# Scaling rows by 1/sigma on ScalarE and turning them with the PE transpose, in place of a product with a diagonal

## The edit

The eight 128x128 diagonals and their buffer are gone. ScalarE multiplies the rows themselves by 1/sigma, in place, once VectorE has written them (eight instructions of 128x256 for m, two groups of four of 128x512 for r, in each layer); `turn_pair` then always uses the PE transpose against the identity. ScalarE's piece for the m mixer moves from chunk 63 to chunk 66; those of the r mixer stay at their chunks. "The halved third norm" of the change's short description is code that both kernels have.

```diff
-        def turn_pair(view, pair, scale):
+        def turn_pair(view, pair):
...
-                    if scale is None:
-                        mm = nc.tensor.transpose(to, mine, k.ident[:, :])
-                    else:
-                        mm = matmul(k, to, mine, scale(t), True, True)
+                    mm = nc.tensor.transpose(to, mine, k.ident[:, :])
             mm.then_inc(turned, 1)
...
@@ pe_turns_m
-                        pe.wait_ge(m_diag, layer + 1)
-
-                        pe.wait_ge(m_rows_set, layer + 1)
-                    turn_pair(y, pair, lambda t: diag[:, 2 * pair + t, :])
+                        pe.wait_ge(m_scaled, layer + 1)
+                    turn_pair(y, pair)
...
@@ pe_turns_r
-                        pe.wait_ge(r_diag, layer * 2 + pair // 4 + 1)
-
-                        pe.wait_ge(r_rows_set, layer * 2 + pair // 4 + 1)
+                        pe.wait_ge(r_scaled, layer * 2 + pair // 4 + 1)
...
-                    turn_pair(rv, pair, lambda t: diag[:, 2 * (pair // 2) + t, :])
+                    turn_pair(rv, pair)
...
@@ act_heads
-                yield layer * N_CHUNKS + 63
+                yield layer * N_CHUNKS + 66
 
                 act.wait_ge(m_inverse, layer + 1)
+
+                act.wait_ge(m_rows_set, layer + 1)
                 for i in range(8):
-                    last = S.activation(diag[:, i, :], k.ident[:, :], ACT.Copy, scale=inverse[:, i:i + 1])
-                last.then_inc(m_diag, 1)
+                    mine = y[:, i % 2, i // 2 * M_DV:(i // 2 + 1) * M_DV]
+                    last = S.activation(mine, mine, ACT.Copy, scale=inverse[:, i:i + 1])
+                last.then_inc(m_scaled, 1)
...
@@ act_retention
                         act.wait_ge(r_inverse, layer * 2 + a // 2 + 1)
 
-                        act.wait_ge(turned, layer * N_TURNS + TURNS["yr"])
+                        act.wait_ge(r_rows_set, layer * 2 + a // 2 + 1)
                         for i in range(2 * a - 2, 2 * a + 2):
-                            last = S.activation(diag[:, i, :], k.ident[:, :], ACT.Copy, scale=inverse[:, i:i + 1])
-                        last.then_inc(r_diag, 1)
+                            mine = rv[:, i % 2, i // 2 * R_DV:(i // 2 + 1) * R_DV]
+                            last = S.activation(mine, mine, ACT.Copy, scale=inverse[:, i:i + 1])
+                        last.then_inc(r_scaled, 1)
```

More of the change, by code:

```diff
@@ L2283, in second_block @@
         r_scores, r_weighed, r_sums, r_set = [sem(n) for n in ("r_scores", "r_weighed", "r_sums", "r_set")]
-        m_inverse, m_rows_set, m_diag, r_inverse, r_rows_set, r_diag = [
-            sem(n) for n in ("m_inverse", "m_rows_set", "m_diag", "r_inverse", "r_rows_set", "r_diag")]
+        m_inverse, m_rows_set, m_scaled, r_inverse, r_rows_set, r_scaled = [
+            sem(n) for n in ("m_inverse", "m_rows_set", "m_scaled", "r_inverse", "r_rows_set", "r_scaled")]
         merged_set, f_high_set, f_set, pw_sums, pw_set, out_set, out_stored = [
@@ L2299, in second_block @@
             warm=[P, 1], bias_rows=[P, BIAS_ROWS, NC], wide_row=[P, D], decay=[P, H, 3 * P], cos=[P, SEQ], sin=[P, SEQ],
-            wgs_high=(gates_in, F32R), wgs_low=(gates_in, F32R), diag=[P, 8, P],
+            wgs_high=(gates_in, F32R), wgs_low=(gates_in, F32R),
             r_weight=[P, 2, 3 * P], stats=[P, 8, 2, 6], moments=[P, 8, 2], spread=[P, 8], root=[P, 8], inverse=[P, 8],
@@ L2310, in second_block @@
         ((weights_high, weights_low, hT_high, hT_low, warm, bias_rows, wide_row, decay, cos, sin, wgs_high, wgs_low,
-          diag, r_weight, stats, moments, spread, root, inverse, x_stats, x_moments, x_spread, x_root, x_inverse, gate_cols, den,
+          r_weight, stats, moments, spread, root, inverse, x_stats, x_moments, x_spread, x_root, x_inverse, gate_cols, den,
           den_inverse), (_, yrT_low), (_, a1, a2, logs, weight), (_, pw, relu), (_, rg), _) = share(
@@ L2424, in pe_norm_turns @@
             for pair in range(4):
-                turn_pair(y, pair, None)
+                turn_pair(y, pair)
         def pe_gates(pe):
@@ L2578, in pe_tail @@
                     for pair in (2 * group, 2 * group + 1):
-                        turn_pair(x, pair, None)
+                        turn_pair(x, pair)
         LHS = {"bm": ymT, "br": yrT, "ff2": f}
```

## What the kernel has to compute

```python
def head_layernorm(y, g, n_heads):
    B, S, W = y.shape
    yf = y.astype(jnp.float32).reshape(B, S, n_heads, W // n_heads)
    mu = jnp.mean(yf, axis=-1, keepdims=True)
    var = jnp.mean(jnp.square(yf - mu), axis=-1, keepdims=True)
    yn = ((yf - mu) * lax.rsqrt(var + EPS)).reshape(B, S, W)
    return yn * g.astype(jnp.float32)
...
        y_m = (jax.nn.sigmoid(mo.astype(f32)) * head_layernorm(hm, m_norm_g[i], M_HEADS)).astype(dt)
...
        y_r = (jax.nn.silu(rg.astype(f32)) * head_layernorm(hr, r_norm_g[i], R_HEADS)).astype(dt)

        merged = jax.nn.sigmoid(gm) * (y_m @ w_bm[i]) + jax.nn.sigmoid(gr) * (y_r @ w_br[i])
        x = x + merged @ w_out[i]
```

## Baseline

| | |
|---|---|
| time, median of 3 runs | 3699.07 us (3698.11 to 3701.45) |
| time of the profiled execution | 3701.42 us |
| its span in the trace | 3699.6 us |
| TensorE matmul, busy | 3260.8 us (88%) |
| VectorE, busy | 2525.6 us (68%) |
| ScalarE, busy | 1764.4 us (48%) |
| first layer of the second block, 2423 to 3062 us: TensorE busy | 628.33 of 639.00 us |
| second layer, 3062 to 3700 us: TensorE busy | 621.84 of 638.00 us |

### One profiled run, no edit

The page is one execution under the profiler, slowest core; times in us unless marked ns, Lnnn a source line. Parts: engine busy times, 40 slices in busy tenths (PEclk is TensorE's granted clock), DMA queues, the critical chain, the costliest instruction groups (busy, mean ns, idle before and its releaser), DMA issues. The chain is left out here.

```text
span 3699.6 us, 38221 instructions
## 1 busy us (share of the span) xinstructions
PE 3260.8 (88%) x12876; PEld 2039.9 (55%) x12876; DVE 2525.6 (68%) x5106; ACT 1764.4 (48%) x3833; POOL 853.9 (23%) x778
## 2 busy tenths in 40 slices
PE   6878888887898889888787878789999999999998
PEld 3454443432354434446322222279888978988896
DVE  2577778867777787657677677576665657665655
ACT  2334545444554565544444444355454545555453
POOL 0024344444433444410444444300000000000000
PEclk8989999999999999999999999999999999999999
DMA  9979999999999999973999999965655655565553
GB/s 398 371 286 418 418 419 406 419 419 416 413 398 417 419 414 417 414 270 100 411 421 421 421 420 421 394 192 168 190 182 160 186 181 164 167 185 187 159 188 131
DMA packets 280468, 1163.47 MB, mean 314 GB/s; under 512 B 31144, under 2 KB 33704, under 8 KB 175824
## 3 DMA queue, kind: packets, MB, share of 16 engines
q0 software_dynamic: 110592, 805.36, 52.7%
q1 hardware_dynamic: 169296, 355.45, 29.2%
q10 hardware_dynamic: 384, 0.23, 0.0%
HBM read 1159.79 MB, written 1.15 MB: 314 GB/s over the span
## 5 line engine op out<-in xcount | busy, mean ns | idle before, releaser
L86 PE MATMUL psum<-rows,diag 128*128 128x512 f32 x3072 | 1495.8, 623 | 313.6 <-ACT diag L2164 312.9
L2120 DVE CUSTOM_DVE_ANT_0 rows<-rows,h 128x1024 f32<-128x1024 f32 x768 | 939.3, 1224 | 497.6 <-DMA rows<-in_p_uv,place 495.7
L86 PEld LDWEIGHTS psum<-rows,diag 128*128 128x128 f32 x3072 | 562.0, 195 | 1160.3 <-ACT diag L2164 660.7
L2016 POOL DMA_INDIRECT rows<-in_p_uv,place x768 | 849.9, 1107 | 1429.4 <-PE psum L86 1130.2
L2867 DVE TENSOR_TENSOR weights_low<-landing,weights_high 128x1024 fp32r<-128x1024 f32 x400 | 487.8, 1224 | 382.5 <-ACT weights_high L2814 381.6
L2814 ACT CAST weights_high<-landing 128x1024 fp32r<-128x1024 f32 x400 | 417.9, 1049 | 561.7 <-PE psum L86 379.1
L2151 ACT ACTIVATE acted<-dots 128x1 f32<-128x1 f32 x768 | 155.2, 202 | 926.1 <-DVE dots L2120 924.4
L86 PE MATMUL psum<-weights_high,hT_high 128*128 128x512 f32 x832 | 350.9, 422 | 16.3 <-DVE h L694 6.7
L2164 ACT ACTIVATE diag<-ident,weight 128x128 f32<-128x128 f32 x768 | 308.5, 402 | 70.4 <-ACT weight L2157 0.4
L86 PE MATMUL psum<-weights_low,hT_high 128*128 128x512 f32 x832 | 325.2, 391 | 0.0
L86 PE MATMUL psum<-weights_high,hT_low 128*128 128x512 f32 x832 | 325.2, 391 | 0.0
(11 more groups left out here) (433 smaller groups left out, 3900.9 us busy)
## 6 DMA issues: line engine op xcount, KB each, us to landing
landing<-in_w_in SPq DMA_DIRECT2D x192, 512.0 KB, 3.9
landing<-in_w_ff SPq DMA_DIRECT2D x128, 512.0 KB, 4.3
landing<-in_w_mod SPq DMA_DIRECT2D x48, 1024.0 KB, 9.2
landing<-in_a_w_in SPq DMA_DIRECT2D x64, 256.0 KB, 7.5
landing<-in_w_br SPq DMA_DIRECT2D x32, 512.0 KB, 3.8
rows<-in_p_uv,place POOLq DMA_INDIRECT x768, 15.3
lat_landing<-in_b_w_in SPq DMA_DIRECT2D x48, 256.0 KB, 7.3
landing<-in_a_w_out SPq DMA_DIRECT2D x32, 256.0 KB, 7.9
```

The lines of the kernel that those rows point to most:

```text
L86: return k.nc.tensor.matmul(out, lhsT, rhs, start=first, stop=last)
L2016: k.nc.gpsimd.indirect_dma_start(rows[:, n % ROW_RING, :], None, k.given["p_uv"], bass.IndirectOffsetOnAxis(place[:, g % 4, c:c + 1], 0))\
L2120: V.tensor_tensor_reduce(u, u, token, 1.0, 0.0, ALU.mult, ALU.add, dots[:, g % 4, c:c + 1]).then_inc(dots_done, 1)
```

## Expected

TensorE was taken to set the pace, busy 53.00 of 53.00 us in the retention turns' stretch. 24 turns at 0.41 us give 9.9 us: 3699.1 less 9.9, forecast 3689.3 us, range 3686.8 to 3694.5.

## On the chip

New time over old: 0.9973, so close to no change.

| | before | after |
|---|---|---|
| time, median | 3699.25 us (3697.3 to 3701.69, 14 runs) | 3688.94 us (3686.69 to 3691.93, 14 runs) |
| span of the profiled execution | 3699.6 us | 3684.9 us (time 3686.69 us) |
| TensorE matmul records | 12876 | 12780 |
| ScalarE busy | 1764.4 us | 1769.7 us |

The ratio is 0.9973, with a 95% interval of 0.9966 to 0.9981: faster by 10.3 us, 0.27% (by the interval, 7.0 to 12.6 us). The 96 records fewer are 24 turns times four.

A forecast was written before the change was run, and what follows sets the result against it.

The forecast's parts named there:

- The price of a turn: TensorE, mixers' turns: a transposed turn has four records instead of eight, about 0.40 to 0.44 us less.
- the sum: TensorE, both layers: 12 turns a layer, 24 x 0.41 us, 9.9 us less in all.
- I expect no new wait on TensorE: TensorE at the turns: scaled rows ready in time, y with 3.6 us to spare, so no added wait.
- ScalarE's pieces: ScalarE, scaling rows: about 3.2 us for eight y rows, 2.1 us for four retention rows; some 0.8 us more each.
- similar room: Retention groups on ScalarE: rows ready before their turns with room similar to y's 3.6 us.
- The rival with 3701 us: ScalarE behind VectorE's rows: late casts and copy starve TensorE, 2 us in each of six places; slower given 0.03.

## Review

### Why the prediction was right, and where it was off

**The main cause.** TensorE's queue is full where the turns stand (in the stretch of the retention's turns it is busy for 53.00 of 53.00 us, before and after), and a float32 turn of four blocks costs it four records as a transpose where it costs eight as a product: 0.35 instead of 0.81 us to the next chunk's matmul, 0.42 us less a turn and chunk. In the two traces the stretches with the 24 turns became 9.82 us shorter, and the medians differ by 10.3 us (3699.25 to 3688.94, ratio 0.9966 to 0.9981, which is 7.0 to 12.6 us). With the rows scaled on ScalarE but turned by a product with the identity the kernel took 3700.68 us (ratio 0.9994 to 1.0012), and the stretch with a layer's twelve turns took 169.53 us, as before the change; so it is the transpose and nothing else in the change that pays.

**The price of a turn was right, and the closeness of the sum was partly luck.** The prediction put a turn at 0.40 to 0.44 us less, from the pace of the records, and summed 24 turns at 0.41 to 9.9 us (the product is 9.84, and its 3689.3 us goes by that). The y turns measured 0.42 us. The eight retention turns of a layer gave 3.51 us together, 0.44 each. At these prices the 24 turns are 10.4 us, some 0.5 us more than was summed; a wait that the prediction did not expect, below, takes 0.56 us back. The two errors cancel almost exactly in the traces' 9.82 us. The Trainium skill, in "TensorE: Matmul & The Clock Gate", Part 4 (PE-mode transpose), gives about 275 ns for one 128x128 bf16 transpose inside a kernel. The trace agrees for float32: the mixers' transposes stand at 270 to 274 ns in the records at full clock. Yet they follow one another every 0.11 us, and that is the number that counts on a full queue.

**The step that failed is "I expect no new wait on TensorE"**, by a small size: 0.28 us in each layer. A wait appeared once in each layer, in every traced kernel whose y turns were transposes, and in neither of the two whose y turns were products. The first retention product (`causal_scores` of head 0) stands in the queue behind `pe.wait_ge(turn_low, layer * N_TURNS + TURNS["yr"])`, a count that VectorE reaches only with its last `ymT_low`, the low part of the fourth y turn. By the kernel's code that product writes PSUM bank 4, which held the first y turn; the fourth is in bank 7. A lower count for this one product might remove the wait; that was not tried. TensorE's weight loads of the kernel after, and VectorE's line that ends the wait:

```profile
2643.82 0.19 PEld L86 LDWEIGHTS psum<-weights_high,hT_low 128*128 128x128 f32 x1
2644.48 0.51 PEld L86 LDWEIGHTS psum<-rraw 128*128 128x128 f32 x3 [0.47 <-DVE ymT_low L2841]
```

```profile
2643.56 0.87 DVE L2841 SCALAR_TENSOR_TENSOR ymT_low<-psum,cols,ymT_high 128x256 fp32r<-128x256 f32 x2
```

The same two of the kernel before, where the load has no idle time in front:

```profile
2649.51 0.85 PEld L86 LDWEIGHTS psum<-rraw 128*128 128x128 f32 x4
```

```profile
2648.58 0.87 DVE L2844 SCALAR_TENSOR_TENSOR ymT_low<-psum,cols,ymT_high 128x256 fp32r<-128x256 f32 x2
```

Before, VectorE ended at 2649.45 (2648.58 plus 0.87) and the load came at 2649.51: ready with 0.06 us to spare. With shorter turns TensorE arrives earlier, and VectorE's own work has not become shorter: it ends at 2644.43 and the load stands 0.47 us. What is left of that behind the product is read from the next chunk's first matmul, before and then after:

```profile
2650.96 0.47 PE L86 MATMUL psum<-weights_high,hT_high 128*128 128x512 f32 x1
```

```profile
2645.81 0.48 PE L86 MATMUL psum<-weights_high,hT_high 128*128 128x512 f32 x1
```

From the first y turn to here it is 15.74 us before (2650.96 less 2635.22) and 14.34 after (2645.81 less 2631.47): 1.40 us less, where the four y turns alone make 1.68 (4 x 0.42). So 0.28 us are lost, and nothing behind them gives these back. The wait stands in the trace of the kernel without any scaling too (0.5 us, once a layer), and not in that of the kernel with the rows scaled on ScalarE and turned by products; so it comes from the shorter turns and not from ScalarE's longer pieces. Per layer then 1.40 plus 3.51 is 4.91 us, and twice that the 9.82.

**ScalarE's pieces: right for y, too small for the retention.** The prediction had about 3.2 us for the eight y rows, and they took 3.31 and were ready 3.65 us before their turn, where it had said 3.6. It had about 2.1 us for four retention rows, taken from a copy of the same width, and they took 2.56, so each group adds 1.28 us and not 0.8. The copy read PSUM and had no scale (585 ns for one); the rows are read from SBUF and carry a per-partition scale (713 ns). The Trainium skill, "ScalarE: Activation LUTs", section "What ACT_TABLE_LOAD costs", puts an instruction of N columns at 186 ns plus 0.833 N, plus 93 for each [128,1] operand, with 93 of overlap between neighbours. An estimate worked out from these figures is 706 ns for 512 columns with one scale, 2.54 us for four in a row, and 492 ns for 256 columns. The trace agrees: 713 ns, 2.56 us and 494 ns. Which of the two differences makes the copy shorter no run here separates. The error did no harm: with all scaling left out the kernel took 3690.47 us, the change's own ratio of 0.9973. The prediction gave the retention's rows "similar room" to the 3.6 us of the y rows; they had 12.5 us before the first group's turns, and 12.3 before the second's.

**The rival with 3701 us** (casts and copies late behind VectorE's rows, at 2 us for each of six places) was right that ScalarE's pieces delay the next cast, and wrong that TensorE feels it. ScalarE never stood waiting for the rows: each scaled group begins with no idle time before it. Behind the y rows the next cast began 4.17 us after the one ahead of them, where it was 2.72 us in the kernel with the scaling left out, so it was 1.45 us late; the cast after that one was on time again. That late cast made no wait on TensorE. The casts run up to four chunks ahead of it, and the 1.67 us of idle time that usually stand before each cast take up the delay within two casts.

**TensorE's clock was not in the prediction.** From the second layer's first norm to its first y turn nothing was changed, and yet the trace after is 1.01 us shorter there (210.43 against 211.44 us). Before the second layer's first norm TensorE stands idle for 7.7 us in every kernel, and the transposes behind it run at the lower level. Busy time and granted clock (PEclk) of the same stretch, and of the part of it in which the clock was low, and the first product behind the transposes; kernel before, and then after:

```profile
3055.00:3065.00 10.00, 6.13 (x33) 6.14 (x34) 7.02 (x18) 5.65 (x11) 0.00 (x0) 0.55 0.00 1
3058.86:3063.70 4.84, 4.83 (x23) 4.84 (x24) 2.81 (x7) 3.64 (x9) 0.00 (x0) 0.50 0.00 0
...
3062.19 0.56 PE L2404 MATMUL psum<-hT_high,weights_high 128*128 128x256 f32 x1
```

```profile
3046.26:3056.26 10.00, 6.14 (x41) 6.15 (x42) 7.08 (x18) 5.53 (x11) 0.00 (x0) 0.66 0.01 2
3050.12:3052.90 2.78, 2.78 (x13) 2.78 (x14) 0.76 (x2) 1.61 (x4) 0.00 (x0) 0.50 0.00 0
...
3053.26 0.36 PE L2404 MATMUL psum<-hT_high,weights_high 128*128 128x256 f32 x1
```

A granted clock of 0.50 is the 1.2 GHz level. Before, it still held 4.84 us after the first transpose; in the trace after, it held for 2.78 us and rose to the 2.4 GHz level while the last of the sixteen transposes ran: they span 3.39 us, and 3.67 before. So the first product behind them took 0.36 us after the change and 0.56 before it, and from the first transpose to the ninth product it was 4.18 us where it was 5.18: the 1.01 us lies there. The kernel with the scaling left out, which turns with transposes as well, has 0.56 us again, so the transposed turns alone don't bring the early rise. From this norm to the first y turn the five traced kernels (before, after, and the three variants) took 210.43 to 211.86 us, and in the first layer, where no changed instruction had run yet, 210.89 to 211.60. What decides the moment of the rise stays open.

### What to carry to other kernels

Where TensorE's queue is full, count its records and their spacing, not what is multiplied: a float32 product that only moves data (with an identity, or a diagonal) costs twice the records of a transpose (0.81 us against 0.35 for four blocks here), and a scale folded into it is no bargain if another engine has idle time within reach. Then look for handshakes that were met with almost no margin (here 0.06 us): when TensorE gets faster, those can become waits and take a part of the gain back. And size a piece of ScalarE by an instruction with the same operands and the same source, not by one of the same width alone.

### What the hardware showed that was not expected

- Full-width float32 transposes and the halves of float32 products follow one another at the same pace, 0.11 us a record at a granted clock of 1.00: eight records span 1.03 to 1.05 us in either form. Their weight loads differ in the records (138 to 143 ns for the transposes, 187 to 192 ns for the products) without changing that pace.
- A scaled 128x512 float32 row on ScalarE, SBUF to SBUF, took 707 to 732 ns, an unscaled copy of the same width from PSUM 564 to 592 ns.
- After an idle of 7.7 us on TensorE the granted clock rose again at different moments in the five traces, one of each kernel: 2.8 us after the first instruction in the kernel after, more than 4.8 us in the kernel before. That moved the following stretch by up to 1.4 us (210.43 to 211.86), a seventh of the change's whole effect. In the trace of the kernel after TensorE had run nothing but transposes between the idle time and the rise.
